# Expert capacities in a routed SwiGLU: 128 and 64 rows in turn, in place of 128, 64 and then 96 and 64

### Which function is being tuned?

```python
D_MODEL, N_EXP, TOP_K, E_FF = 1024, 8, 2, 3584

def dense_swiglu(h, w_in, w_out):
    gate, up = jnp.split(h @ w_in, 2, -1)
    return (jax.nn.silu(gate) * up) @ w_out

def moe_swiglu(h, router, w_in, w_out):
    logits = (h @ router).astype(jnp.float32)
    top_val, top_idx = lax.top_k(logits, TOP_K)
    gates = jax.nn.softmax(top_val, -1)
    combine = jnp.einsum('blk,blke->ble', gates, jax.nn.one_hot(top_idx, N_EXP, dtype=jnp.float32)).astype(h.dtype)
    out = dense_swiglu(h, w_in[0], w_out[0]) * combine[..., 0:1]
    for e in range(1, N_EXP):
        out = out + dense_swiglu(h, w_in[e], w_out[e]) * combine[..., e:e + 1]
    return out
```

### What was edited?

Places 2, 4 and 6 get a capacity of 128 rows in place of 96. The code for 96 rows is rewritten as well (32 by 128 pieces, one copy in place of two), but it is emitted only where a capacity is 96, and after the change no capacity is. The memory image, the order of the experts, the tiles and the ring are as before.

```diff
--- before.py
+++ after.py
@@ -1695,7 +1695,7 @@
                 norm(PAIRS - 1)
                 dve_link.sync(dve)
         WIDE, MID, HALF = T, 3 * T // 4, T // 2
-        MAIN_CAPS = [WIDE, HALF] + [MID, HALF] * 3
+        MAIN_CAPS = [WIDE, HALF] * 4
         REST_CAPS = [WIDE] * NE
 
         drop(NCONST[2])
@@ -1939,12 +1939,12 @@
                                                   w[:, j, 256 * x:256 * x + 256], start=start, stop=stop,
                                                   tile_position=(0, HALF * x))
                     else:
-                        for lo, hi in ((0, 32), (32, HALF), (HALF, MID)):
-                            nc.tensor.matmul(out[lo:hi, 0:3 * P], h[:, j, lo:hi], w[:, j, 0:3 * P], start=start, stop=stop,
-                                             tile_position=(0, lo), skip_group_check=True)
                         for r in range(3):
-                            mm = nc.tensor.matmul(out[MID:P, r * P:(r + 1) * P], h[:, j, 32 * r:32 * r + 32], w[:, j, 3 * P:4 * P],
-                                                  start=(start and r == 0), stop=stop, tile_position=(0, MID), skip_group_check=True)
+                            for x in range(4):
+                                u, o = (x, r * P) if x < 3 else (r, 3 * P)
+                                mm = nc.tensor.matmul(out[32 * x:32 * x + 32, r * P:(r + 1) * P], h[:, j, 32 * u:32 * u + 32],
+                                                      w[:, j, o:o + P], start=(start and r == 0), stop=stop,
+                                                      tile_position=(0, 32 * x), skip_group_check=True)
                 mm.then_inc(m.used, 1)
 
             def transposes(i):
@@ -1973,15 +1973,13 @@
                             mm = nc.tensor.matmul(ps[6][HALF * h:HALF * h + HALF, :], aT[:, f % 2, o:o + HALF],
                                                   w[:, f, 512 * h:512 * h + 512], start=start, stop=stop, tile_position=(0, HALF * h))
                         else:
-                            o = 512 * h
-                            for lo, hi in ((0, 32), (32, HALF), (HALF, MID)):
-                                nc.tensor.matmul(ps[6 + h][lo:hi, 0:3 * P], aT[:, f, lo:hi], w[:, f, o:o + 3 * P], start=start, stop=stop,
-                                                 tile_position=(0, lo), skip_group_check=True)
                             for r in range(3):
-                                mm = nc.tensor.matmul(ps[6 + h][MID:P, r * P:(r + 1) * P], aT[:, f, 32 * r:32 * r + 32],
-                                                      w[:, f, o + 3 * P:o + 4 * P],
-                                                      start=(start and r == 0), stop=stop, tile_position=(0, MID),
-                                                      skip_group_check=True)
+                                for x in range(4):
+                                    u, o = (x, r * P) if x < 3 else (r, 3 * P)
+                                    a = aT[:, f, 32 * u:32 * u + 32] if f < 3 else aT[:, u, 96:128]
+                                    mm = nc.tensor.matmul(ps[6 + h][32 * x:32 * x + 32, r * P:(r + 1) * P], a,
+                                                          w[:, f, 512 * h + o:512 * h + o + P], start=(start and r == 0), stop=stop,
+                                                          tile_position=(0, 32 * x), skip_group_check=True)
                 mm.then_inc(m.used, 1)
 
             def weights(q):
@@ -2048,14 +2046,8 @@
                 act.wait_ge(m.tr, m.base + i + 1)
                 if i >= 2:
                     m.consumed(act, out_at(i - 2))
-                n, aT = m.width(i), actT[:, i % 2]
-                if m.caps[i // KC] == MID:
-                    blocks = ps[4][:, 0:n].rearrange("p (r t) -> p r t", r=3)
-                    nc.scalar.activation(aT[:, 0:3, 0:MID], blocks[:, :, 0:MID], ACT.Copy)
-                    nc.scalar.activation(aT[:, 3, 0:MID].rearrange("p (r t) -> p r t", r=3), blocks[:, :, MID:P], ACT.Copy)\
-                        .then_inc(m.aT, 1)
-                else:
-                    nc.scalar.activation(aT.rearrange("p f t -> p (f t)")[:, 0:n], ps[4][:, 0:n], ACT.Copy).then_inc(m.aT, 1)
+                n = m.width(i)
+                nc.scalar.activation(actT[:, i % 2].rearrange("p f t -> p (f t)")[:, 0:n], ps[4][:, 0:n], ACT.Copy).then_inc(m.aT, 1)
 
             def weights(q):
                 act.wait_ge(m.Ct, m.base + q + 1)
```

### Where does the old version spend its time?

One profiled execution on the slowest core, in us unless ns is written; L12 is line 12 of the kernel. 1 busy time (PEld: TensorE's weight loads), 2 busy tenths in 40 slices (PEclk: granted clock), 3 DMA queues, 4 the chain that ended last, 5 costly groups with the idle time before them and its releaser, 6 DMA issues. The chain is left out here.

```text
span 2134.8 us, 36739 instructions
## 1 busy us (share of the span) xinstructions
PE 1933.7 (91%) x16513; PEld 1559.3 (73%) x16513; DVE 606.0 (28%) x1266; ACT 316.7 (15%) x639; POOL 41.1 (2%) x65
## 2 busy tenths in 40 slices
PE   5898987978999989878888879999999999999996
PEld 3786877877788868768787744456996699669953
DVE  4436565553200024635655310000000000100002
ACT  1012122220000014322222110000001100110011
POOL 0001000000000000000000000000000000000000
PEclk9999998989999999988999879999999999999999
DMA  9719431010443324100000079799999999999994
GB/s 352 281 63 427 171 158 80 1 80 9 158 158 147 129 112 174 40 6 11 11 11 6 1 322 387 276 390 428 425 421 420 428 425 417 428 426 425 408 429 191
DMA packets 37119, 492.75 MB, mean 231 GB/s; under 512 B 4379, under 2 KB 4540, under 8 KB 7324
## 3 DMA queue, kind: packets, MB, share of 16 engines
q1 hardware_dynamic: 36956, 490.33, 55.8%
HBM read 487.95 MB, written 2.36 MB: 230 GB/s over the span
## 5 line engine op out<-in xcount | busy, mean ns | idle before, releaser
L1946 PE MATMUL bank<-ring,arena 128*32 128x128 f32 x2016 | 227.6, 273 | 0.0
L1943 PE MATMUL bank<-ring,arena 128*32 128x384 f32 x2016 | 224.8, 487 | 2.5 <-DMA ring<-in_experts 2.5
L1946 PEld LDWEIGHTS bank<-ring,arena 128*32 128x32 f32 x2016 | 217.9, 110 | 0.0
L1938 PE MATMUL bank<-ring,arena 128*64 128x256 f32 x1792 | 204.8, 381 | 2.4 <-DMA ring<-in_experts 2.4
L1938 PEld LDWEIGHTS bank<-ring,arena 128*64 128x64 f32 x1792 | 126.2, 137 | 79.8 <-issue 22.7
L2140 DVE TENSOR_TENSOR arena<-bank,arena 128x256 f32<-128x256 f32 (+2 forms) x56 | 28.4, 508 | 545.3 <-PE bank L1946 154.8
L1229 PE MATMUL bank<-arena,ring 128*128 128x256 f32 x704 | 155.3, 382 | 4.0 <-DVE arena L290 3.8
L1229 PEld LDWEIGHTS bank<-arena,ring 128*128 128x128 f32 x704 | 134.0, 191 | 24.5 <-issue 4.1
L2096 ACT ACTIVATE arena<-bank 128x256 f32<-128x256 f32 (+2 forms) x56 | 25.3, 451 | 699.3 <-PE bank L1946 294.4
L1350 PE MATMUL bank<-arena,ring 128*128 128x256 f32 x512 | 115.6, 388 | 6.4 <-DVE arena L290 3.8
L1350 PEld LDWEIGHTS bank<-arena,ring 128*128 128x128 f32 x512 | 98.6, 194 | 24.8 <-issue 5.8
(11 more groups left out here) (368 smaller groups left out, 2506.3 us busy)
## 6 DMA issues: line engine op xcount, KB each, us to landing
ring<-in_experts SPq DMA_DIRECT2D x168, 2048.0 KB, 20.3
ring<-in_stream SPq DMA_DIRECT2D x61, 2048.0 KB, 11.0
arena<-in_masks SPq DMA_DIRECT2D x1, 1280.0 KB, 5.3
xT<-in_xT SPq DMA_DIRECT2D x1, 1024.0 KB, 6.1
arena<-in_s0gd SPq DMA_DIRECT2D x4, 256.0 KB, 3.3
out_sgd<-arena SPq DMA_DIRECT2D x4, 256.0 KB, 2.5
out_y<-arena SPq DMA_DIRECT2D x4, 256.0 KB, 2.5
arena<-in_hfw SPq DMA_DIRECT2D x1, 544.0 KB
```

The costliest lines, as they stand in the source:

```text
L1938: mm = nc.tensor.matmul(out[HALF * x:HALF * x + HALF, 0:256], h[:, j, 0:HALF], w[:, j, 256 * x:256 * x + 256], start=start, stop=stop, til ...
L1943: nc.tensor.matmul(out[lo:hi, 0:3 * P], h[:, j, lo:hi], w[:, j, 0:3 * P], start=start, stop=stop, tile_position=(0, lo), skip_group_check= ...
L1946: mm = nc.tensor.matmul(out[MID:P, r * P:(r + 1) * P], h[:, j, 32 * r:32 * r + 32], w[:, j, 3 * P:4 * P], start=(start and r == 0), stop=s ...
```

### What were the times without the change?

| | before |
|---|---|
| median of 3 runs | 2136.59 us (2134.57 to 2142.03) |
| profiled execution, its own time | 2136.59 us |
| its span in the trace | 2134.8 us |
| TensorE matmul busy | 1933.7 us (91%) |
| VectorE, ScalarE busy | 606.0 us (28%), 316.7 us (15%) |
| time of the DMA packets, as a share of 16 engines' span (q1) | 55.8% |
| read from HBM | 487.95 MB, of which the expert tiles are 168 issues of 2048 KB |
| mean granted TensorE clock | 0.950 of full speed |

### What was predicted before the run?

TensorE was taken to set the end, streaming 512 columns where 384 had been. Three experts at 32 us each, 96 us, less about 6 us of waits, gave about 90 us more: 2227 us, range 2216 to 2237 us.

### What happened to the run time?

Slower: a run takes 4.4% more time than it did.

The changed kernel takes 2232.05 us (median of 3 runs, 2229.65 to 2232.11) against 2136.59 us; over all runs the ratio is 1.0437, 95% interval 1.0406 to 1.047. The profiled execution took 2228.06 us, with a span of 2226.3 us against 2134.8 us, so the two traces differ by 91.5 us.

A forecast was written before the change was run, and what follows sets the result against it.

The forecast's parts named there:

- The balance of TensorE and transfers: Expert places: 96 rows had TensorE and transfers balanced; 128 rows is set by TensorE alone, with idle time for transfers.
- The strongest way to the other side: Later 128-row steps run at the transfers' pace, pairs keep their length, time stays at 2136 us; chance of same 0.02.
- The place of 128 rows: Each of three changed places takes about 148 us against 119.02 us, 29 us more.
- The neighbours: Places of 64 rows lose some 3 us per pair to the last projection, first gate product and wider gather.
- waits for tiles: TensorE's waits for weight tiles, 4.0 and 2.4 us in the rows shown, vanish; about 6 us come back.
- the ring is full behind every place of 128 rows: Weight tile ring at the end of each 128-row expert: full, so TensorE's waits vanish, about 6 us back.
- The rewritten code for 96 rows: Code for capacity 96, not emitted after the change: worth nothing.
- The sum of 90 us: Whole kernel: 32 us for each of three experts, 96 us, less about 6 us of waits, about 90 us slower.

### Why was the prediction right, and which terms were off?

**The main cause.** The change costs 95.5 us because three experts' places (a place is the turn of one expert) now run matmuls of 512 columns where groups of 384 columns had run side by side, and TensorE is what sets the length of these places. One product of eight blocks takes 6.86 us and took 5.16 us; one of 256 columns, in the places of 64 rows, takes 3.50 us, so the time goes with the columns. A place has 21 such products, of which 19 lie in its own window and one in each neighbour's. Each of the three windows went from 119.0 to 119.6 us to 149.52 us, 90.4 us together. From the first of the eight places on, TensorE's busy time grew by 102.7 us (957.03 less 854.35 us) and its idle time fell by 8.3 us, which makes the 94.3 us by which this part of the trace is longer. With a quarter of those matmuls left out, and the capacity of 128 rows, the gather, the copies and the transfers kept, the kernel took 2128.9 us: the whole loss is in the matmuls.

The trace shows the product as float32 work at the granted clock of 1.00, which is the 2.4 GHz level. The Trainium skill, in "FP8 and Floating Point Precision" under "TensorE Precision Notes", says that true float32 makes four passes through the array. An estimate from that page, with one column a clock assumed for each pass, is 8 x 512 columns x 4 passes at 2.4 GHz, 6.83 us, and with 384 columns 5.12 us; the measured 6.86 and 5.16 us agree.

**The balance of TensorE and transfers: right.** It was said that 96 rows had balanced the two and that a place of 128 rows is set by TensorE alone. In the windows the DMA share goes from 1.00 to 0.85 in the changed places, at a granted clock of 1.00 and with TensorE never idle. With half of every tile left unread, the changed kernel took 2226.79 us and each changed place still 149.52 us, so the transfers set nothing there. The strongest way to the other side, places of 128 rows at the pace of the transfers, is thereby refuted.

**The place of 128 rows: right in kind, a little small.** It was put at about 148 us, from the 140.29 us of place 0, the first one, with one output product of the expert before it (3.6 us) and four scatters (3.7 us, 0.92 us each) added. It took 149.52 us. Two terms were too small. A step with a scatter takes 22.29 us and place 0's step without one takes 21.04 us, so a scatter costs 1.25 us there and 5.0 us for four. The end of the kernel, where 0.92 us was measured, runs four scatters in a row; within a step, one scatter stands between products, and costs more. The first step of a changed place takes 17.96 us and that of place 0 13.73 us, 4.2 us more where 3.6 us had been put.

**The neighbours: two terms whose sum was closer than its parts.** The forecast was 9 us lost in the HALF places (those of 64 rows) and 6 us given back as waits for tiles vanish, 3 us net. In the traces the HALF places after the first three 128-row places grew by 5.75 us and the last HALF place with the end of the kernel shrank by 1.84 us, which makes 3.9 us. TensorE's busy time in these four grew by 11.3 us. Of it, 9.3 us stands against the 9 us of the forecast; the other 2.0 us is the same matmuls at the end of the kernel taking longer (L1994 4.54 against 3.69 us, L264 6.56 against 5.41 us), in a window with a granted clock of 0.92 against 0.96, which the forecast didn't have. Idle time fell by 7.4 us in these places and by 0.95 us in the three changed ones, 8.3 us in all. So the waits were put too small: 6 us came from two lines, and the same view has a third of 2.5 us, 8.9 us together. The kernel before with half of every tile left unread, so that no wait for a tile is left, took 2125.52 us, 10.9 us less. That the larger gift of the waits and the slower end nearly cancel is luck.

**That the ring is full behind every place of 128 rows** was read from waits of TensorE, which don't show the ring itself. The changed kernel bears it out: TensorE waits for no tile after the very first one.

**The rewritten code for 96 rows: right that it is worth nothing here,** since no capacity of 96 is left. It isn't harmless in itself: with the capacities of before put back and that code kept, the kernel took 2284.87 us, with 38.5 us in the first of its three places of 96 rows in which TensorE stood idle and waited for nothing that the trace shows.

**What is left open.** The sum of 90 us stands against 94.3 us from the first place on, 91.5 us between the two whole traces and 95.5 us between the medians. Up to the first place, where the code is the same, the trace of the changed kernel happens to be 2.8 us shorter; over the runs here this stretch varies by 4.5 us. The profiled execution of the changed kernel took 2228.06 us and its three timed runs 2229.65 to 2232.11 us; that spread isn't attributed.

### What carries over to other kernels?

In this kernel a product's price was the columns it streams: 3.50, 5.16 and 6.86 us for 256, 384 and 512 columns a block. So padding that fits the array exactly can still be dear: 128 rows for up to 96 tokens cost 30 us a place at the same number of weight bytes. Where two resources are balanced by a small ring, look which of them waits in each place before changing the size of one: here TensorE had less than 0.5 us of idle time in a place of 96 rows, so the added columns showed nearly in full, and the time that the transfers now stand idle bought back no more than the 8 us of waits for tiles. Before splitting a matmul into more small ones to keep an array group filled, count instructions as well as columns.

### What did the runs show of the hardware that was not expected?

With the capacities of before put back and the rewritten code kept, every block of a product in a place of 96 rows takes twelve short matmuls, each with a weight load of its own, and TensorE stood idle again and again, mostly for 1 to 3 us. In the first such place 31 packets of instructions of 16 KB each were loaded. Between two pauses lie 128 matmuls and as many weight loads, or two or three times that many, give or take a missing record: the pauses stand 256 records, or a multiple of 256, apart. In the kernel before, with half as many matmuls in such a place, 16 packets were loaded and TensorE paused at none. The starts and lengths of some instruction packets in the trace with the pauses, beside the next start of TensorE after a pause:

```
packet starts   it took   ends      TensorE starts again
1483.38 us      1.07 us   1484.45   1484.80 us
1547.97 us      0.94 us   1548.91   1549.16 us
1595.69 us      0.97 us   1596.66   1596.84 us
```

In these three, TensorE goes on 0.2 to 0.35 us after a packet has come. That isn't the rule, though: of the twenty pauses in this place four end so, and twelve end 2.4 us or more after the last packet had come. The Trainium skill, in "Runtime: NRT & Kernel Launch" under "Instruction fetch mechanics", says that instructions are refilled in blocks of 16 KiB, 256 instructions, and that crossing a block is mostly hidden. The 256 records between pauses and the 16 KB packets agree, and so does the place of 96 rows before, without a pause; that it is hidden doesn't hold for the rewritten form, where the pauses came to 38.5 us of 169.52 us. What holds TensorE at the border of a block (packets that come late, the transfers of tiles on the same engines, or something behind the packet's arrival) was not tried.
